# First pair's weights before the last modulation chunks, and what follows in the weight ring

### What does this kernel compute?

```python
mod_x = silu(c) @ ada_w[l] + ada_b[l]          # 6 * 1024 values, for tokens
mod_c = silu(c_ctx) @ ada_w[l] + ada_b[l]      # the same for the context
sh1, sc1, g1, sh2, sc2, g2 = split(mod_x, 6)
hx = rmsnorm(x, norm1_w[l]) * (1.0 + sc1) + sh1
hc = rmsnorm(xc, norm1_w[l]) * (1.0 + sc1c) + sh1c
proj = h @ w_in[l]                             # aq, akv, conv, k, q, o, ... column groups
...
x = x + g2 * conv_ffn(hx, ffn_w_up[l], ..., ffn_w_down[l])   # last step of block one, layer 1: "dn1"
...
x = x + 0.5 * rms_norm(swiglu(rms_norm(x, g_ffn1_pre[l]), ffn1_wg[l], ffn1_wu[l], ffn1_wd[l]), g_ffn1_post[l])
```

### What does the change do?

The plan is reordered at the head of layer 0. The first pair's weights ("aq", block 0) are taken ahead of chunks 3 and 1. The second block of chunk 1 does not take the next slot: `rows_past` skips one (`self.slot_at += half`) so that it goes to slot 1, past the slot in which the first pair's weights still lie. TensorE computes chunk 3, then product 1 of the first pair, then chunk 1 and the turns of both, then the other six products. (The words of the change speak of two products ahead of the second half; in the code the call `behind_first` stands at `x == 1`, so one product of the seven stands ahead of chunk 1.) VectorE makes token difference t1 and the weight sums ahead of the second half of the modulation; before, t1 stood behind tile 5. Since two chunks now come after the first pair in the plan, the banks move too. The pair "aq" 0 has banks 5, 6, 7, 0 (before: 1, 2, 3, 4), and "aq" 1 has the same four.

```diff
-FIRST_WEIGHTS = 7
+FIRST_WEIGHTS = 8
...
+    def rows_past(self, l, c):
+        name = f"rows{l}.{c}"
+        unit = self.take_units(name, 1)[0]
+        for half in range(2):
+            self.slot_at += half
+            self.take_blocks(name, f"ada{l}", 1, SLOT, 2 * c + half)[0].after = unit
...
+        if l == 0:
+            plan.pair_in(f"aq{l}", h, 0, True)
+            plan.rows(l, EARLY[2])
+            plan.blocks[f"rows{l}.{EARLY[2]}"][0].after = plan.chunk()
+            plan.rows_past(l, EARLY[3])
+            for c in EARLY[2:]:
+                plan.take_units(f"columns{l}.{c}", 1)
         if l:
             plan.joint(f"norm1{l}", l, JOINT1, f"aq{l}", h)
-        for j in range(1 if l else 0, 2):
-            plan.pair_in(f"aq{l}", h, j, True)
+        plan.pair_in(f"aq{l}", h, 1, True)
...
+            def before1(q):
+                return [b for b in order1[:q] if b.slot == order1[q].slot][-1], 0
...
-            stream(plan.weights1[FIRST_WEIGHTS:], lambda p: (order1[n_early + p], 0))
+            stream(plan.weights1[FIRST_WEIGHTS:], lambda p: before1(RING + n_early + p))
...
+                    if behind_first and x == 1:
+                        behind_first()
...
+                def second_half_of_modulation():
+                    rows(l, EARLY[3])
+                    for c in EARLY[2:]:
+                        columns(l, c)
...
                 for k in range(KD):
+                    if k == (KD // 2 if modulate else KD - 2) and after_half:
+                        after_half()
                     if k % 4 == 0 and modulate:
                         modulate(k // 4)
-                    if k == KD - 2 and after_half:
-                        after_half()
```

More of the change, by code:

```diff
@@ L368, in make_plan @@
             plan.take_units(f"norm1{l}", 1)
-            for i, c in enumerate(EARLY):
+            for c in EARLY[:2]:
                 plan.rows(l, c)
-                if i in (1, 3):
-                    plan.take_units(f"columns{l}.{EARLY[i - 1]}", 1)
-                    plan.take_units(f"columns{l}.{c}", 1)
+            for c in EARLY[:2]:
+                plan.take_units(f"columns{l}.{c}", 1)
         h = 2 * P if full else P
+        if l == 0:
[4 more added lines that the diff above has]
+            for c in EARLY[2:]:
+                plan.take_units(f"columns{l}.{c}", 1)
         if l:
             plan.joint(f"norm1{l}", l, JOINT1, f"aq{l}", h)
-        for j in range(1 if l else 0, 2):
-            plan.pair_in(f"aq{l}", h, j, True)
+        plan.pair_in(f"aq{l}", h, 1, True)
         plan.gemm(f"akv{l}", f"akv{l}", 1, SLOT, 2)
@@ L895, in _ @@
             sp.dma_start(par[:, :], dram["par"]).then_inc(parameters_landed, 16)
+            def before1(q):
+                return [b for b in order1[:q] if b.slot == order1[q].slot][-1], 0
             early = plan.weights1[RING // 2:FIRST_WEIGHTS]
             n_early = sum(len(blocks) for blocks, *_ in early)
-            stream(early, lambda p: (order1[p], 0))
+            stream(early, lambda p: before1(RING + p))
             sp.dma_start(con[:, NCON_FIRST:], dram["con"][:, NCON_FIRST:]).then_inc(constants_landed, 16)
-            stream(plan.weights1[FIRST_WEIGHTS:], lambda p: (order1[n_early + p], 0))
+            stream(plan.weights1[FIRST_WEIGHTS:], lambda p: before1(RING + n_early + p))
             def before2_first(p):
@@ L1203, in attention1, with seven @@
                         turn(n + 1)
-            def seven(b, s, pair, n, act, made, used, begins, ends, l=0, ring=wsum, midway=None):
+            def seven(b, s, pair, n, act, made, used, begins, ends, l=0, ring=wsum, midway=None, behind_first=None):
                 def quarter(q):
@@ L1260, in lead_wait, with in_pair @@
                         pe.wait_ge(turned1_ready, T.next(turned1_ready))
-                def in_pair(name, j, x, midway=None):
+                def in_pair(name, j, x, midway=None, behind_first=None):
                     pair = plan.pairs[name][j]
@@ L1268, in in_pair @@
                     seven(plan.blocks[name][j], x % IN_RING, pair, KD // 2, act, isums_made, isums_used, True, True, 0,
-                          in_sum, midway)
+                          in_sum, midway, behind_first)
                 return in_pair
@@ L1355, in _ @@
                     norm_sums(f"norm1{l}", 0, midway=lambda: rows(l, EARLY[0]))
[L1356 to L1361, removed]
+                    rows(l, EARLY[1])
+                    for c in EARLY[:2]:
+                        columns(l, c)
+                    for half in range(2):
+                        rows_half(l, EARLY[2], half)
                 else:
@@ L1367, in _ @@
                 in_pair = in_pairs(l, c0)
+                def second_half_of_modulation():
+                    rows(l, EARLY[3])
+                    for c in EARLY[2:]:
+                        columns(l, c)
                 for j in range(2):
-                    in_pair(f"aq{l}", j, j)
+                    in_pair(f"aq{l}", j, j, None, second_half_of_modulation if l == 0 and j == 0 else None)
                     if l and j == 0:
```

### Where does the old version spend its time?

The page is one execution under the profiler, slowest core; times in us unless marked ns, Lnnn a source line. Parts: engine busy times, 40 slices in busy tenths (PEclk is TensorE's granted clock), DMA queues, the critical chain, the costliest instruction groups (busy, mean ns, idle before and its releaser), DMA issues.

```text
span 3453.1 us, 53715 instructions
## 1 busy us (share of the span) xinstructions
PE 3326.3 (96%) x22386; PEld 2958.6 (86%) x22386; DVE 2125.1 (62%) x4271; ACT 669.6 (19%) x1587; POOL 183.6 (5%) x140
## 2 busy tenths in 40 slices
PE   7999999998999999989999999999999999999998
PEld 5888745787888888878999999987899999977898
DVE  3578643466554167754798786634586886544685
ACT  2101431002221011232122111023211211032211
POOL 0000000004443300000000000000000000000000
PEclk8999999999999999999999999999999999999999
DMA  6243001223223343303454444632444444633343
GB/s 232 76 171 122 25 25 61 98 86 114 94 86 119 137 156 141 144 25 140 167 195 164 167 167 151 184 135 86 147 166 164 149 166 152 186 118 104 141 171 123
DMA packets 66384, 453.71 MB, mean 131 GB/s; under 512 B 7392, under 2 KB 10848, under 8 KB 14048
## 3 DMA queue, kind: packets, MB, share of 16 engines
q1 hardware_dynamic: 65376, 446.09, 36.2%
q10 hardware_dynamic: 768, 4.20, 0.7%
HBM read 445.02 MB, written 1.05 MB: 129 GB/s over the span
## 4 chain that ended last, share of the span: by engine, by line
PE 88%; DVE 7%; DMA 2%; ACT 2%; issue 1%; SPq 0%; DVEq 0%; ACTq 0%
PE bank L1234 62%; PE bank L950 14%; DVE conv_sum L2555 3%; PE bank L1513 2%; PE bank L1062 1%; PE bank L1082 1%; PE bank L1015 1%; PE bank L1000 1%; PE bank L1107 1%; PE bank L1548 1%; PE bank L1167 1%; PE bank L1189 1%; DMA weight_ring<-w_o 1%; PE bank L1178 1%; DVE normed L2211 0%
## 5 line engine op out<-in xcount | busy, mean ns | idle before, releaser
L1234 PE MATMUL bank<-normed,weight_ring 128*128 128x128 f32 (+1 forms) x5472 | 771.1, 298 | 24.1 <-ACT normed L1710 17.6
L1234 PEld LDWEIGHTS bank<-normed,weight_ring 128*128 128x128 f32 x5472 | 715.9, 194 | 62.6 <-issue 25.9
L1234 PE MATMUL bank<-normed,mixer_small 128*128 128x128 f32 (+1 forms) x3040 | 390.7, 284 | 3.0 <-DVE normed L2951 2.3
L1234 PEld LDWEIGHTS bank<-normed,mixer_small 128*128 128x128 f32 x3040 | 370.1, 194 | 9.0 <-issue 4.4
L1234 PE MATMUL bank<-region_a,weight_ring 128*128 128x128 f32 (+1 forms) x2128 | 294.5, 293 | 0.6 <-DVE region_a L2510 0.6
L1234 PEld LDWEIGHTS bank<-region_a,weight_ring 128*128 128x128 f32 x2128 | 272.2, 192 | 11.6 <-issue 2.0
L1234 PE MATMUL bank<-turned,weight_ring 128*128 128x256 f32 (+1 forms) x944 | 199.1, 354 | 0.0
L1234 PEld LDWEIGHTS bank<-turned,weight_ring 128*128 128x128 f32 x944 | 163.8, 191 | 18.2
L950 PE MATMUL bank<-turned,weight_ring 128*128 128x256 f32 x768 | 178.3, 382 | 0.0
L2589 DVE TENSOR_TENSOR mixer_small<-weight_ring 128x512 f32<-128x512 f32 (+1 forms) x160 | 107.6, 672 | 92.1 <-PE bank L1234 66.4
L950 PEld LDWEIGHTS bank<-turned,weight_ring 128*128 128x128 f32 x768 | 141.6, 190 | 24.5 <-issue 7.2
(11 more groups left out here) (326 smaller groups left out, 4870.6 us busy)
## 6 DMA issues: line engine op xcount, KB each, us to landing
weight_ring<-w_ada SPq DMA_DIRECT2D x48, 1024.0 KB, 5.9
weight_ring<-w_up SPq DMA_DIRECT2D x44, 1024.0 KB, 4.8
weight_ring<-w_f1up SPq DMA_DIRECT2D x44, 1024.0 KB, 4.8
weight_ring<-w_f2up SPq DMA_DIRECT2D x44, 1024.0 KB, 4.8
weight_ring<-w_gt SPq DMA_DIRECT2D x32, 1024.0 KB, 4.7
weight_ring<-w_qk SPq DMA_DIRECT2D x24, 1024.0 KB, 4.8
weight_ring<-w_v SPq DMA_DIRECT2D x20, 1024.0 KB, 5.2
weight_ring<-w_pj SPq DMA_DIRECT2D x16, 1024.0 KB, 4.8
```

Source lines behind the costliest of these rows:

```text
L1234: mm = nc.tensor.matmul(bank[u.bank][:, pair.columns(p)], lhs(k), rhs(k), start=begins and p in pair.opens and k == 0, stop=ends and p in ...
```

### How fast was the old version?

| | |
|---|---|
| Median of three runs | 3450.67 us |
| Span of the profiled execution, core 0 | 3453.1 us |
| PE busy | 3326.3 us (96%) |
| DVE busy | 2125.1 us (62%) |
| ACT busy | 669.6 us (19%) |
| DMA | 453.71 MB, mean 131 GB/s |
| Mean granted TensorE clock | 0.981 |

### What happened to the run time?

Change in run time: +0.28%.

| | before | changed |
|---|---|---|
| Median, 13 runs each | 3451.06 us (3444.91 to 3455.90) | 3458.63 us (3456.34 to 3464.49) |
| Ratio, 95% interval | | 1.0028 (1.0020 to 1.0036) |
| Span of the profiled execution | 3453.1 us | 3456.4 us |
| PE busy, mean granted clock | 3326.3 us, 0.981 | 3320.4 us, 0.983 |
| DMA | 453.71 MB | 453.71 MB |

The account below looks back on a forecast made before the run. TensorE, holding 88% of the chain of waits, was taken to bound the kernel. Head gain 3.3 less 0.2 and handover loss 10.8 plus 0.5 net +8.2 us, so 3450.67 becomes 3458.9 us, range 3453.0 to 3464.

Parts of the forecast that it names:

- Two places, nothing between: Whole program: the change moves work only in the first 57 us and at the block one to two handover near 1925 us.
- Head, the cover and the path: First pair: chunk 1 ends at 38.2 to 39.9, product 6 starts at 45.5 to 47.2 against 49.38; gain 3.3 us.
- Head, to whom it is owed: First pair on VectorE: t1 and the weight sums both leave the second scaling's path, made from 30.0 to 33.9 in idle time.
- The last block of chunk 1: Ninth place in the load queue: lands at 37.1 us, or 35.2 at the pitch, moving chunk 1's end at most 0.5 us.
- Bank wait of aq 1: Head, second aq block: its product 1 waits for a bank that aq 0 held, 0.2 us lost.
- Handover: Block one to two: first f1up load waits for dn1's last product, its sums delay VectorE's mixing; product 5 loses 10.8 us.
- Clock behind the pause: After the handover pause: low clock costs 2.8 us, 0 to 1.1 more than before; 0.5 us taken as loss.
- The sum: Whole kernel: head -3.1 and handover +11.3 give +8.2 us, 0.24% slower.
- The forecast's last step: From profiled span to median: span 3453.1 to 3461.3 us, execution 2.4 us above the median, so median 3450.67 to 3458.9.
- The signs: Timeline checks at head and handover: product 1, t2 and product 6 times, and TensorE's idle times for load and token difference.

Follow-up runs that it names:

- e1: The changed kernel with the ring brought back, block two taking the slot after the one used last instead of rounding up to slot 0: 3449.30 us, ratio 0.9992.
- e8: The kernel before with one edit, token difference t1 made ahead of the second modulation half; weights, plan and ring untouched: 3446.85 us, ratio 0.9996.
- e2: The kernel before with the ring turned by one, one slot skipped among the k weights of layer 0: 3462.24 us, ratio 1.0036.
- e3: The kernel before with the ring turned by two, one slot skipped among the conv weights and one among the k weights: 3460.85 us, ratio 1.0032.
- e4: The kernel before with the ring turned by three, two slots skipped among the conv weights and one among the k weights: 3451.58 us, ratio 1.0007.
- e5: The changed kernel, ring still turned, with VectorE's two f1up sums moved behind the last dn1 mixing and the residual: 3456.44 us, ratio 1.0024.
- e7: The changed kernel with the ring aligned as in e1 and no product ahead of chunk 1: 3447.98 us, ratio 0.9992.
- e12: The same kernel as e1 (changed kernel, ring brought back), run again beside e11 for its time: 3450.83 us, ratio 0.9996.
- e11: The same kernel as e8 (kernel before with only t1 moved earlier), run again for its time: 3448.91 us, ratio 0.9990.
- e6: The changed kernel with the ring aligned as in e1 and two products, 1 and 5, ahead of chunk 1: 3449.19 us, ratio 1.0002.

### Why was the prediction right, step by step?

- **Two places, nothing between.** Right. e1 removes one, e8 has only the other.
- **Head, the cover and the path.** Right in kind: t1 left the path, chunk 1 and its turn entered it. Product 6 came at 44.96, before the 45.5 to 47.2 foretold, since both blocks of chunk 1 ran at the high clock (2.08 us together) and ended at 37.8, where I had 38.2 to 39.9. The second scaling at 39.28 was expected at 39.8 to 41.5. Two misses met there: product 1 began at 33.16, a microsecond later than the 32.2 foretold, and took a microsecond less. The term was 3.3 and measured 4.4 in this pair of traces. Part of that is luck: where the head was unchanged, product 6 stood at 49.38, 48.88, 48.83 and 46.89 (before, e2, e3, e4), on average 48.5; where t1 was early and at most one product ahead, between 44.52 and 45.80 (the changed kernel, e1, e5 and e7 to e12), on average 45.0. So 3.5 us, for 3.3 predicted. It is not a matter of when a trace begins: counted from the start of chunk 0's product in the same traces, the averages are 25.6 and 22.1 us, 3.5 again.
- **Head, to whom it is owed.** Where I set "t1 out of the path" and "weight sums early" side by side, only the first was needed (e8). The step did not ask what the old order would give with t1 moved alone. e8 reaches the same 44.97.
- **The last block of chunk 1.** It landed at 36.7 (issued at 30.03, 6.7 us), between 35.2 and 37.1. The Trainium skill, DMA: Bandwidth & Descriptors, section Queues, rings and completion order, has each DMA engine take turns between its queues. The rows fit that but do not show it: there is one packet of the instruction queue in 32 to 38 us, among the weight loads at 0.97 to 1.02 of 16 engines (32 to 36 us), and no row tells which load it delayed.
- **Bank wait of aq 1.** 0.2 foretold; the lead of 4.4 us at product 6 is 4.1 at the start of akv, the product behind aq 1 (64.29, before 68.37), so 0.3. The head's net gain is 3.5 - 0.3 = 3.2 us, where I had 3.1.
- **Handover.** 10.8 us foretold for product 5, 10.8 measured, and e3, e4 and e5 fit the same sum of rows: landing 4.7 (4.8 measured), two sets of sums 5.2 (1927.10 to 1932.17 = 5.1), the mixing, the residual, the difference. One row was misread: 1920.03 in the earlier trace rows is not the first of the two sums but the second; the first stood at 1913.78. So VectorE's idle time was 18.2 us where 7 to 8 were foretold. The sum did not hang on it, since both sums stand behind the landing whatever their old places.
- **Clock behind the pause.** 0.5 foretold. Up to the first sum of squares the changed kernel lost 10.6 against the one trace of before, and 11.3 against the mean of seven normal handovers; so the term 10.8 + 0.5 = 11.3 is met only against the mean. From product 5 to the first sum of squares, always the same work, before took 7.06 us and e11, with the clock at 2.4 GHz all along, 5.43. Behind long pauses it took 6.86 (the changed kernel, pause 7.04 us), 7.68 (e2, 7.17), 8.08 (e3, 10.1) and 7.14 (e4, 5.8). So the low clock cost 1.4 to 2.7 us there. The step took 2.8 for it, from rows at the head, and then 0.5 of the difference; against before's 1.6 the four lose 0.4 more on average. The granted clock behind product 5, in the changed kernel and then in e3:

```profile
1936.00:1941.00 5.00, 4.83 (x30) 4.86 (x31) 4.69 (x9) 0.54 (x2) 0.00 (x0) 0.68 0.01 3
```

```profile
1933.00:1938.00 5.00, 4.73 (x22) 4.76 (x23) 4.69 (x9) 0.64 (x2) 0.00 (x0) 0.50 0.01 3
```

The Trainium skill, TensorE: Matmul & The Clock Gate, section What's actually happening, has the clock gated at half rate after idling, by which the price would be paid once for a pause and be no larger for a long one. The changed kernel's trace fits that (6.86 against 7.06); e2 and e3 do not (0.6 and 1.0 us more than before), so by the measurement the prediction's 0.5 was the better term.
- **The sum.** +11.3 - 3.2 = +8.1; the medians show +7.6, the means +8.5 and the ratio +9.7. That the median came within 0.3 us of the forecast is luck: the runs of the changed kernel alone spread over 8 us. The forecast's last step, from span to median, compared unlike things: the changed kernel's profiled execution has a span of 3456.4 us and a run time of 3458.23. It does no harm, since 3450.67 + 8.2 is the same 3458.9.
- **The signs.** Foretold and measured: product 1 near 32 to 33 (33.16), t2 at 44 to 46 (43.59), product 6 at 45.5 to 47 (44.96), TensorE idle 4.5 to 5 us for the load (4.83) and 8 us for the token difference (7.04).

### What carries over to other kernels?

A ring whose order is fixed couples distant places: whoever skips or adds a slot should look, at every point where the ring is rounded or re-entered, at which user the first load there waits for. An engine that works in order should not have work on a transfer that may be late standing ahead of work whose inputs are there. And of a change with several parts, try the smallest alone first: here one line moved on VectorE gave the whole gain, and the reordered plan added only the loss.

### What did the runs show of the hardware?

A handover that is the same work in the same order takes 9.45 us or 11.08 us from the last dn1 group to the first sum of squares. It was 11.1 in before, e6, e7 and e12, and 9.45 in e1, e8 and e11 (mean 10.4). The pause of TensorE is 2.29 us in all seven and product 5 comes 4.02 us behind the start of that group; the granted clock behind it differs. The stretch of ten us behind the last dn1 group, first in e11 and then in e12 (columns as above, clock ahead of the DMA share):

```profile
1921.00:1931.00 10.00, 7.71 (x66) 7.45 (x65) 9.30 (x21) 1.88 (x5) 0.00 (x0) 1.00 0.31 108
```

```profile
1924.00:1934.00 10.00, 7.71 (x55) 7.55 (x54) 9.39 (x21) 1.70 (x4) 0.00 (x0) 0.83 0.29 107
```

In e11 the clock stays at 2.4 GHz over the pause; in e12 it falls. So the same pause costs nothing or 1.6 us. Behind the pauses of 5.8 to 10.1 us (the changed kernel, e2, e3, e4) all four traces paid, 1.4 to 2.7 us. There are other places where traces of the same work part, by up to 3.3 us between 200 and 262 us and by up to 4.4 us between 302 and 355 us; not each was followed to the clock. The runs of before spread over 11 us (13 runs) to 18 us (35 runs), so a gain of 3 us is seen best in the stretch of the trace where it arises.
